# Two models in one launch: the mixer's steps reordered around the late conditioning tiles, and the second model's front in token halves with one statistic for two norms

**Trace summary.** How to read it: one execution, slowest core, us unless ns; L and a number is a source line. 1 busy time by engine, 2 the same in 40 slices (tenths; PEclk the granted TensorE clock), 3 DMA queues, 4 the chain that set the end, 5 groups by cost and what they waited for, 6 DMA issues and landing times.

```text
span 1372.3 us, 19169 instructions
## 1 busy us (share of the span) xinstructions
PE 1154.1 (84%) x8174; PEld 773.3 (56%) x8174; DVE 423.2 (31%) x896; ACT 260.3 (19%) x511; POOL 38.9 (3%) x45
## 2 busy tenths in 40 slices
PE   6899767588887878887887459999979998999996
PEld 2787456422222222222222338668978998679996
DVE  1339342411000110111001282385554224216322
ACT  2031221100000000000000130042312134005523
POOL 0000000000000000000000200000000000000000
PEclk8999878599999999999999689999989999999999
DMA  9953916689999999999999504330021133333310
GB/s 367 346 184 126 359 72 245 230 358 427 426 426 427 428 427 393 420 427 423 428 427 370 192 8 176 123 123 1 4 105 38 62 123 123 123 123 124 123 63 31
DMA packets 77652, 322.60 MB, mean 235 GB/s; under 512 B 9232, under 2 KB 12304, under 8 KB 65168
## 3 DMA queue, kind: packets, MB, share of 16 engines
q1 hardware_dynamic: 74448, 311.10, 57.5%
q0 software_dynamic: 3136, 10.49, 2.0%
HBM read 309.25 MB, written 12.32 MB: 234 GB/s over the span
## 4 chain that ended last, share of the span: by engine, by line
PE 64%; DMA 11%; DVE 7%; PEld 7%; issue 6%; ACT 3%; PEldq 0%; SPq 0%; POOL 0%; POOLq 0%; ACTq 0%; DVEq 0%
PE bank L661 15%; PE bank L975 14%; DMA ring<-in_w_up 8%; PE bank L472 7%; PE bank L676 6%; PEld bank L472 5%; PE bank L990 2%; PE bank L448 2%; PE bank L836 2%; DMA ring<-in_ada_w 1%; PE bank L829 1%; PE bank L1002 1%; PE bank L942 1%; PE bank L652 1%; ACT work L1269 1%
## 5 line engine op out<-in xcount | busy, mean ns | idle before, releaser
L661 PE MATMUL bank<-ring,work 128*64 128x512 f32 x992 | 239.3, 635 | 31.3 <-ACT work L1269 19.6
L472 PE MATMUL bank<-work,ring 128*128 128x256 f32 x832 | 187.1, 387 | 11.1 <-DVE work L1730 5.4
L472 PEld LDWEIGHTS bank<-work,ring 128*128 128x128 f32 x832 | 160.3, 194 | 37.4 <-issue 6.2
L661 PEld LDWEIGHTS bank<-ring,work 128*64 128x64 f32 x992 | 74.9, 138 | 174.7 <-issue 161.7
L975 PE MATMUL bank<-work,ring 128*128 128x128 f32 x1280 | 148.0, 276 | 5.0 <-DVE work L2123 3.8
L975 PEld LDWEIGHTS bank<-work,ring 128*128 128x128 f32 x1280 | 144.9, 192 | 8.6 <-DVE work L2123 4.2
L676 PE MATMUL bank<-ring,work 128*64 128x512 f32 x496 | 113.3, 599 | 16.0 <-DVE work L1868 16.0
L1865 DVE TENSOR_TENSOR work<-bank,work 128x256 f32<-128x256 f32 x32 | 13.6, 425 | 305.4 <-ACT work L1271 305.4
L676 PEld LDWEIGHTS bank<-ring,work 128*64 128x64 f32 x496 | 32.8, 136 | 76.5 <-issue 53.1
L1271 ACT ACTIVATE work<-bank 128x256 f32<-128x256 f32 x32 | 12.3, 384 | 258.4 <-PE bank L661 258.4
L1872 DVE COPY work<-bank 128x512 f32<-128x512 f32 x32 | 22.1, 692 | 122.2 <-PE bank L676 122.2
(11 more groups left out here) (421 smaller groups left out, 1298.6 us busy)
## 6 DMA issues: line engine op xcount, KB each, us to landing
ring<-in_w_gate SPq DMA_DIRECT2D x31, 2048.0 KB, 16.0
ring<-in_w_up SPq DMA_DIRECT2D x31, 2048.0 KB, 20.4
ring<-in_w_down SPq DMA_DIRECT2D x31, 2048.0 KB, 20.4
ring<-in_ada_w SPq DMA_DIRECT2D x12, 2048.0 KB, 12.0
ring<-in_a_w_in SPq DMA_DIRECT2D x8, 2048.0 KB, 8.4
ring<-in_w_in SPq DMA_DIRECT2D x5, 2048.0 KB, 17.1
yrow_scratch<-work SPq DMA_DIRECT2D x64, 128.0 KB, 19.1
ring<-in_ple_gate SPq DMA_DIRECT2D x4, 2048.0 KB, 7.9
```

Source lines behind the costliest of these rows:

```text
L472: last = pe.matmul(bank[:, j * T:(j + 1) * T], w[:, c, fs[i + j] * P:(fs[i + j] + 1) * P], rhs[:, c, :], start=(c == 0), stop=(c == nc_ - 1))
L661: last = pe.matmul(psum[2 + p_][64 * half:64 * half + 64, :], x_c, gate_up[:, c, half], start=(c == 0), stop=(c == DC - 1))
```

**Old kernel.**

| | before |
|---|---|
| time, median of 3 (lowest to highest) | 1374.98 us (1374.24 to 1377.56) |
| the profiled execution: its own time, its span | 1374.41 us, 1372.3 us |
| PE, DVE, ACT busy | 1154.1 us (84%), 423.2 us (31%), 260.3 us (19%) |
| mean granted TensorE clock | 0.943 |
| mixer: h ready, first projection begins | 39.35 us |
| mixer: conditioning block (`ada4` to `ada11`) on PE | 129.98 to 154.75 us |
| mixer: 31-tap convolution on DVE (line 1538, 60 of 62 taps) | 106.38 us, 23.84 us long |
| granted clock, 140 to 160, 160 to 180, 180 to 200 us | 1.00, 0.67, 0.65 |
| PE busy in the same stretches | 19.29, 9.31, 11.85 of 20 us |
| second model: last residual operation of the experts (line 1894) ends | 778.96 us |
| second model: PE's waits from 820 to 1000 us, in total | 3.6 us |
| granted clock, 785 to 790, 795 to 805, 805 to 810, 810 to 830 us | 1.00, 0.50, 0.64, 1.00 |

**Reference program.**

```python
def first_block(...):
    cond = jax.nn.silu(c)
    mod = (cond @ ada_w[l] + ada_b[l])[:, None, :]
    sh_m, sc_m, g_m, sh_f, sc_f, g_f = jnp.split(mod, 6, axis=-1)
    h = rms_norm(x, norm_mix_g[l]) * (1.0 + sc_m) + sh_m
    y = hybrid_mixer(h, ...)
    x = x + g_m * y
    h = rms_norm(x, norm_ffn_g[l]) * (1.0 + sc_f) + sh_f
    y = hierarchical_moe(h, ...)
    x = x + g_f * y
    return rms_norm(x, final_norm_g)

def hybrid_mixer(h, ...):
    z, xbc, dt_raw, q, k, v, f_logit, glu_a, glu_b = jnp.split(h @ w_in, splits, axis=-1)
    y_ssd = ssd_mixer(z, xbc, dt_raw, ...)              # 4-tap convolution, silu, scan in 2 chunks, gate by silu(z), rms
    y_att = forgetting_attention(q, k, v, f_logit, ...)  # 4 heads of 64, rms
    y_cnv = conformer_conv(glu_a, glu_b, ...)            # 31-tap convolution, layer norm, silu
    return jnp.concatenate([y_ssd, y_att, y_cnv], axis=-1) @ w_out

def second_block(x, ...):
    xn = rms_norm_2(x, norm_pre[0])
    x_prev = jnp.pad(xn, ((0, 0), (1, 0), (0, 0)))[:, :-1]
    xmix = xn[None] + (x_prev - xn)[None] * mu[:, None, None, :]
    rkvg = jnp.einsum('cbsd,cde->cbse', xmix[:4], w_in)
    w_pre = w0 + jnp.tanh(xmix[4] @ w1) @ w2
    a = jax.nn.sigmoid(a0 + (xmix[5] @ a1) @ a2)
    ...
```

**Patch.** Mixer: the input tiles come in another order (the gated convolution first, z last), so VectorE does the 31-tap convolution early and the 4-tap one in four pieces later; the attention scores go before the last projection; the late conditioning tiles are dealt out one by one between the small steps of the mixer's end; ScalarE takes the four copies of the transposed probabilities from VectorE. Front of the second model: the residual's squares, their sum, its root, the normalised tokens and the r blend are done for tokens 0 to 127 and then 128 to 255; the two norms share one sum, weighted by gain^2 + eps, with eps^2 added under the root; r is projected in four pieces (token half by weight tile) ahead of the low-rank projections; the plain statistic of the final norm is made beside it; two weight tiles instead of one are asked for before the gather of the expert rows.

```diff
 
 def mixer_weight_tiles(w_in):
 
-    return [[(0, 512, 512)], [(0, 1024, 512)], [(0, 2056, 260), (260, 1536, 8)], [(0, 2316, 512)],
-            [(0, 0, 512)], [(0, 1544, 512)]]
+    return [[(0, 2316, 512)], [(0, 2056, 260), (260, 1536, 8)], [(0, 1544, 512)],
+            [(0, 512, 512)], [(0, 1024, 512)], [(0, 0, 512)]]
 
 
...
             for j in range(n):
                 post_tile(f"{name}{j}", (0, SLOT, P, DC, cols(w, 512 * j, 512)))
 
+        square("rwkv_r", a["a_w_in_2"][0, 0], 2)
         post_tile("lora", (0, 512, P, DC, cols(a["a_w1_2"][0], 0, 64)), (512, 512, P, DC, cols(a["a_a1_2"][0], 0, 64)),
                   (1024, D, 64, 1, a["a_w2_2"][0].unsqueeze(1)), (2048, D, 64, 1, a["a_a2_2"][0].unsqueeze(1)))
-        for i, name in enumerate("rkvg"):
-            square(f"rwkv_{name}", a["a_w_in_2"][0, i], 2)
+        for i, name in enumerate("kvg"):
+            square(f"rwkv_{name}", a["a_w_in_2"][0, 1 + i], 2)
         post_tile("ple_w", *[(2 * D * l, 2 * D, P, 2, a["ple_w_2"][l].rearrange("(c p) n -> p c n", p=P)) for l in range(2)])
         square("rwkv_out", a["a_w_out_2"][0], 2)
         square("ple_gate0_", a["ple_gate_2"][0], 2)
...
             pe.wait_ge(*V.at("corner"))
             ada_tiles(0, 4)
             pe.wait_ge(*V.at("h"))
-            project(slot(use_tile("win0")), h, ("xbc0", "xbc1"))
+            project(slot(use_tile("win0")), h, ("glu_a", "glu_b"))
             release_tile()
-            project(slot(use_tile("win1")), h, ("xbc2", "xbc3"))
-            release_tile()
-
-            w = slot(use_tile("win2"), pitch=268)
+
+            w = slot(use_tile("win1"), pitch=268)
             for t in range(TT):
                 bank = banks.open(pe, f"e{t}")
                 for c in range(DC):
                     last = pe.matmul(bank[:, 0:268], h[:, c, t * P:(t + 1) * P], w[:, c, :], start=(c == 0), stop=(c == DC - 1))
                 last.then_inc(*banks.filled())
             release_tile()
-            project(slot(use_tile("win3")), h, ("glu_a", "glu_b"))
+            project(slot(use_tile("win2")), h, ("q", "k"))
+            release_tile()
+            project(slot(use_tile("win3")), h, ("xbc0", "xbc1"))
             release_tile()
 
             pe.wait_ge(*V.at("cumin"))
...
-            project(slot(use_tile("win4")), h, ("z0", "z1"))
+            project(slot(use_tile("win4")), h, ("xbc2", "xbc3"))
+            release_tile()
+
+            pe.wait_ge(*banks.emptied("q"))
+            pe.wait_ge(*banks.emptied("k"))
+            for hd in range(4):
+                r = slice(64 * (hd % 2), 64 * (hd % 2) + 64)
+                bank = banks.open(pe, f"s{hd}")
+                pe.matmul(bank[:, 0:P], qk[r, hd // 2, 0:P], qk[r, 2 + hd // 2, 0:P], start=True, stop=True)
+                pe.matmul(bank[:, P:3 * P], qk[r, hd // 2, P:T], qk[r, 2 + hd // 2, :], start=True, stop=True)\
+                  .then_inc(*banks.filled())
+
+            pe.wait_ge(*V.at("conv"))
+            bank = banks.open(pe, "ln_mean")
+            for c in range(2):
+                last = pe.matmul(bank[:, 0:T], ones, chunks(m["sg"], 2)[:, c, :], start=(c == 0), stop=(c == 1))
+            last.then_inc(*banks.filled())
+            project(slot(use_tile("win5")), h, ("z0", "z1"))
             release_tile()
...
-            project(slot(use_tile("win5")), h, ("q", "k"))
-            release_tile()
-            ada_tiles(4, 12)
-
+            ada_rows(4)
+            ada_rows(5)
+            ada_columns(4)
             pe.wait_ge(*banks.emptied("brow"))
             pe.wait_ge(*V.at("xde"))
             bank = banks.open(pe, "st")
...
-            pe.wait_ge(*banks.emptied("q"))
-            pe.wait_ge(*banks.emptied("k"))
+            ada_rows(6)
+            ada_columns(5)
+            pe.wait_ge(*V.at("probs"))
             for hd in range(4):
-                r = slice(64 * (hd % 2), 64 * (hd % 2) + 64)
-                bank = banks.open(pe, f"s{hd}")
-                pe.matmul(bank[:, 0:P], qk[r, hd // 2, 0:P], qk[r, 2 + hd // 2, 0:P], start=True, stop=True)
-                pe.matmul(bank[:, P:3 * P], qk[r, hd // 2, P:T], qk[r, 2 + hd // 2, :], start=True, stop=True)\
-                  .then_inc(*banks.filled())
-
+                bank = banks.open(pe, f"pt{hd}")
+                for j in range(3):
+                    last = pe.transpose(bank[:, j * P:(j + 1) * P], prob[:, hd, j * P:(j + 1) * P], ident)
+                last.then_inc(*banks.filled())
+            ada_rows(7)
+            ada_columns(6)
             pe.wait_ge(*V.at("decay"))
             pe.wait_ge(*V.at("cexp"))
...
-            pe.wait_ge(*V.at("probs"))
-            for hd in range(4):
-                bank = banks.open(pe, f"pt{hd}")
-                for j in range(3):
-                    last = pe.transpose(bank[:, j * P:(j + 1) * P], prob[:, hd, j * P:(j + 1) * P], ident)
-                last.then_inc(*banks.filled())
+            ada_rows(8)
+            ada_columns(7)
             bank = banks.open(pe, "o")
...
-            pe.wait_ge(*V.at("conv"))
-            bank = banks.open(pe, "ln_mean")
-            for c in range(2):
-                last = pe.matmul(bank[:, 0:T], ones, chunks(m["sg"], 2)[:, c, :], start=(c == 0), stop=(c == 1))
-            last.then_inc(*banks.filled())
+            ada_rows(9)
+            ada_columns(8)
             pe_rms(1, [[sq[:, c, :] for c in (0, 1)]])
             pe_rms(2, [[sq[:, c, :] for c in (2, 3)], [sq[:, c, :] for c in (4, 5)]])
+            ada_rows(10)
+            ada_columns(9)
             pe_rms(3, [[sq[:, c, :] for c in (6, 7)]])
+            ada_rows(11)
+            ada_columns(10)
+            ada_columns(11)
             pe.wait_ge(*V.at("y_ssd"))
             pe.wait_ge(*V.at("y_fox"))
             pe.wait_ge(*A.at("silu_ln"))
...
+            mix = [chunks(w_["mix"][:, 2048 * i:2048 * (i + 1)], 8) for i in range(2)]
+            for h_ in range(2):
+                pe.wait_ge(*S.at(f"sq_{h_}"))
+                bank = banks.open(pe, f"rms6_{h_}")
+                for c in range(DC):
+                    last = pe.matmul(bank[:, 0:P], gain_sq[:, c:c + 1].to_broadcast([P, P]), x_sq[:, c, HALVES[h_]], start=(c == 0), stop=(c == DC - 1))
+                last.then_inc(*banks.filled())
+
+            def half_of_r(h_, j):
+
+                w = slot(slot_of[f"rwkv_r{j}"] if h_ else use_tile(f"rwkv_r{j}"))
+                bank = banks.open(pe, f"r{h_}{j}")
+                for f in range(4):
+                    for c in range(DC):
+                        last = pe.matmul(bank[:, f * P:(f + 1) * P], w[:, c, f * P:(f + 1) * P], mix[0][:, c, HALVES[h_]], start=(c == 0), stop=(c == DC - 1))
+                last.then_inc(*banks.filled())
+                if h_:
+                    release_tile()
+
+            pe.wait_ge(*W.at("mix_r0"))
+            half_of_r(0, 0)
             bank = banks.open(pe, "rms5")
-            before = sum(RMS_PARTS[:5])
-            for g, (buf, parts) in enumerate(((sq, (1, 2)), (conv, (3, 3)))):
-                for c in range(DC):
-                    if c in (0, DC // 2):
-                        pe.wait_ge(rms_squares, before + parts[c // (DC // 2)])
-                    last = pe.matmul(bank[:, g * T:(g + 1) * T], ones, buf[:, c, :], start=(c == 0), stop=(c == DC - 1))
+            for c in range(DC):
+                last = pe.matmul(bank[:, 0:T], ones, x_sq[:, c, :], start=(c == 0), stop=(c == DC - 1))
             last.then_inc(*banks.filled())
-
-            xn = w_["xn"].rearrange("p (c t) -> p c t", c=DC)
-            mix = [chunks(w_["mix"][:, 2048 * i:2048 * (i + 1)], 8) for i in range(2)]
+            half_of_r(0, 1)
+            pe.wait_ge(*W.at("mix_r1"))
+            half_of_r(1, 0)
+            half_of_r(1, 1)
+
             lora = ring[:, slot_of["lora"] * SLOT:(slot_of["lora"] + 1) * SLOT]
+            mix_w = chunks(w_["g"], 8)
             pe.wait_ge(*loaded_at["lora"])
             for i in range(2):
-                pe.wait_ge(*W.at(f"mix{i}"))
+                pe.wait_ge(*W.at(("mix_w", "mix_a")[i]))
                 bank = banks.open(pe, f"lora{i}")
                 for c in range(DC):
-                    last = pe.matmul(bank[0:64, 0:T], lora[:, 512 * i + 64 * c:512 * i + 64 * c + 64], mix[i][:, c, :],
+                    last = pe.matmul(bank[0:64, 0:T], lora[:, 512 * i + 64 * c:512 * i + 64 * c + 64], (mix_w, mix[1])[i][:, c, :],
                                      start=(c == 0), stop=(c == DC - 1))
                 last.then_inc(*banks.filled())
             for i in range(2):
                     project(slot(use_tile(f"{name}{j}")), rhs, (f"{out}{2 * j}", f"{out}{2 * j + 1}"))
                     release_tile()
 
-            pe.wait_ge(*W.at("mix2"))
-            project_all("rwkv_r", mix[0], "r")
-            pe.wait_ge(*W.at("mix3"))
-            project_all("rwkv_k", mix[1], "k_")
+            pe.wait_ge(*W.at("mix_k"))
...
-            for i in range(4):
```

(252 more changed lines are left out.)

92 lines of the change are left out of this document (24 added, 68 removed).

**Estimate beforehand.** TensorE's own list was taken as the bound, except two serial pieces where it idles and its clock falls. 1375 - 24 (mixer) - 16 (second model's front) = 1335 us, range 1324 to 1352.

**Effect.** Change in run time: -2.6%.

The changed kernel takes 1339.82 us in the median of 4 runs (1338.85 to 1342.66), against 1375.4 us before: a ratio of 0.9743, with a 95% interval from 0.9724 to 0.9762, so 33 to 38 us are gone. The profiled execution took 1342.66 us, the slowest of the four, with a span of 1340.6 us; its granted clock is 0.957 on average.

What follows compares the result with a forecast made beforehand.

Steps and rivals of the forecast that it cites:

- the front's term: Second model's front, residual to k projection: k starts near 834 us instead of near 850, 16 us saved.
- The mixer's term: Mixer's end: 14 us after the last projection work instead of 38, by moving conditioning tiles there, 24 us saved.
- The way to the other side: Mixer: early 31-tap convolution, about 25 us, delays softplus and TensorE stops at half clock, 1385 us; slower given 0.03.

**Why the prediction was right.**

The change was said to save 24 us in the mixer and 16 us in the second model's front, 1335 us in all with a range of 1324 to 1352. It took 1339.8 us. Covering TensorE's waits with its own later work, and starting the front on half of the tokens, worked as forecast. The mixer's total came out right partly by luck, since its two parts were both wrong and cancelled, and the front's term was too large.

**The main cause.** In the kernel before, TensorE finished all projections and conditioning tiles and then needed 38.2 us (154.75 to 192.93 us) for the mixer's small steps: 19.3 us of its own work and 18.8 us in five waits for VectorE or ScalarE. TensorE had its next results for VectorE, the chunk state and the attention scores, behind the conditioning tiles, at 154.75 and 155.7 us, so VectorE stood idle for 18.8 us beside the tiles and the softmax began when they were through. The change issues the scores at 116.3 us and lays the eight conditioning tiles between the small steps; 1.5 us of wait is left. From the first projection to the output projection it is 130.4 us instead of 153.6: 17.3 of the 23.2 us are waits that are gone, 5.8 us are the same matmuls at a higher granted clock. With the mixer's part alone the kernel took 1351.6 us, 23.2 us less, two thirds of the 35.6 us of the whole. The front of the second model gives the rest: from the residual's last write to the k projection 58.3 us instead of 70.9, and alone it saved 9.3 us (6 to 12).

**The mixer's term: 24 us forecast, 23.2 us measured, by two errors that cancel.** The forecast said that of the 38 us behind the projections and tiles 14 would be left: about 7 us of TensorE's own small steps at the full clock, and about 7 us of the norm chain that nothing covers. What is left is 15.0 us (130.4 less the 115.4 us that the projections and tiles took before), but 13.5 us of it are TensorE's own steps and only 1.5 us is wait. The small steps had taken 19.3 us before. For the first 5.6 us, from 154.75 to about 160.4 us, they already ran at a clock of 1.00, and only the other 13.7 us could shrink; 7 us is too little for both. On the other side the norm chain, 12.1 us from its first sum to the output projection with 6.9 us of it in three reciprocals on VectorE (1.77, 3.37, 1.76 us), was covered but for 1.5 us by the norms' own matmuls and the last tiles.

**Order and dealing out.** With the tiles put back in one block and all else changed, the kernel took 1350.9 us, 11 us more, and TensorE waited 10.6 us for the same norm chain. So with the new order of the steps alone 12.7 us are gone between first and output projection, and dealing the tiles out adds 10.5 us. Which part of the new order gives the 12.7 us was not measured. The 31-tap convolution on VectorE moved from 106.4 to 61.4 us, but before it was through at 130.2 us, when the first of these tiles began, so the long wait for the probabilities was not for it; what its early place allows is the layer norm's first sum at 117.9 instead of 173.9 us.

**The granted clock.** It is the smaller part of the gain. Before, it stood at 0.67 and 0.65 from 160 to 200 us; after, at 0.91 and 1.00. With 40 matmuls of no use put into the waits of the kernel before, it was 1.00 all through, the transposes of the probabilities took 1.53 instead of 2.82 us, and the kernel gained 4.4 us (2.5 to 7.3), no more: what VectorE and ScalarE do in the waits takes as long as it did. The Trainium skill, page "TensorE: Matmul & The Clock Gate", Part 1, describes two states, 1.2 GHz for an idle array and 2.4 GHz for a busy one; these runs agree, with 0.50 in a long wait, as from 795 to 805 us before, and 1.00 where the waits were filled.

**The front's term: 16 us forecast, 12.6 us from residual to k, less 1.2 us lost ahead of it.** This is the step that was mis-sized. The first r matmul came 9.6 us after the residual, not 8. The low-rank part, with the clock full, takes 14.4 us (801.50 to 815.95 us), not 12: at 16.3 us before, with a mean clock of 0.89, it had lost only its first microseconds to the slow clock. R and the second statistic took 34.3 us, not 35. And the gather of the experts' rows came later, which was not in the forecast: the transfer that stores the last expert's rows took 3.55 us instead of 2.36. Two weight tiles are now asked for before it, and the DMA engines still move 215 GB/s from 736 to 740 us, when that store begins. From the copy of the last expert's result to the residual's last write it is 21.7 us instead of 20.5. With the mixer's part alone, which asks for one tile as before, it is 20.5 us; with the front's part alone, which asks for the two, the store took 3.15 us and the stretch is 22.0 us. That the tiles are the cause is read from these traces; no run moved them alone.

**What the halves do.** R for 128 tokens can start while VectorE still blends the other 128. With all 256 tokens at once the kernel took 1348.0 us, 8 us more: r started 18.5 us after the residual instead of 9.6, and k 67.2 us after it instead of 58.3. So the halves give 8.9 of the front's 12.6 us. The rest belongs to the single statistic for two norms and to r going ahead of the low-rank part, which no run separates. The 256 columns gave nothing back, since TensorE had waited 11.3 us, was granted 0.50 from 770 to 780 us, and took 16.3 us for its first tile and 14.0 for the second.

**The way to the other side did not come.** The forecast feared that the 31-tap convolution ahead of the softplus would stall the cumulative sums. VectorE has their input ready at 89.99 us, and TensorE asks for it at 94.61 us; from its first projection to 160 us TensorE has no wait on another engine. The margin is 4.6 us.

**Where the sum ends.** The measured pieces are 23.2 us in the mixer and 12.6 us in the front, less the 1.2 us ahead of it: 34.6 us, beside 35.6 us between the medians. In the one profiled pair the span ends only 31.7 us earlier. The changed kernel's execution began its projections 2.15 us late, behind the first conditioning tiles from memory (5.1 us of waits in all instead of 2.7), and another 2.1 us are lost after k has started, where it was granted 0.91 from 1235 to 1255 us and the kernel before 1.00 in its whole stretch from 1240 to 1300 us. It was also the slowest of its four; the median of the four is 2.8 us below it.

**What to carry to other kernels.**

When an engine's list ends in small steps that wait for others, issue what the others need ahead of a long independent block, and deal the block into the waits that are left; here the new order was worth 12.7 us and the dealing out 10.5 us more. Count the engine's own small steps apart from its waits: only the waits can be covered. Filling waits with useless work to hold the clock gave 4 us in the same place, and 7 us of loss when the fill was nearly twice as long as the wait, so take the time of one added matmul from a trace first: a float32 one of 256 columns cost 0.44 us here, not 0.22. Where one operation per token gates a long projection, start on half of the tokens, and watch whether early weight prefetches are still moving when the last store that others wait for begins.

**What the hardware showed that was not expected.**

A reciprocal on VectorE costs 1.75 us for 128x256 values where a multiplication of two such tensors takes 0.42 us, and three reciprocals are 6.9 us of the 12.1 us norm chain at the mixer's end. The Trainium skill, page "VectorE: DVE Perf Modes", section "First, the fixed hardware budget", says that `Reciprocal` divides iteratively with a repeat count of 8; the trace agrees in kind, with a factor of 4.2.

R in pieces of 128 columns took no longer in place than with 256 columns: 34.3 against 34.2 us from its start to the low-rank part, the second statistic included in both. At the full clock 256 columns are the cheaper form, 28.0 us for r against 29.3, but the longer wait ahead of them cost 2.3 us of slow clock on the first tile, where the first piece of the halves lost 1.2.
